# GpSimd scales the next block's columns only behind the second down product of the last group

### Which function is being tuned?

```python
h = rms_norm(x, norm_mix[i])
m = rms_norm(mem, norm_mem[i])
y_mix, xq = gla_branch(h, gla_w_in[j], gla_w_gate2[j], gla_b_gate[j], gla_out_gain[j])
y_mem = memory_cross_attention(xq, m, w_kv[i])
x = x + jnp.concatenate([y_mix, y_mem.astype(y_mix.dtype)], axis=-1) @ w_out[i]
x = x + sq_relu_mlp(rms_norm(x, norm_mlp[i]), w_up[i], w_down[i])
return rms_norm(x, final_norm)
```

### What was edited?

The scalings wait for one thing more: that TensorE has filled the second bank (pair 1) of product M5 in the last group. M5 is the second product in the order, and its end is interleaved with that of M1. Nothing else is changed.

```diff
                 def scale_columns():
                     pool.wait_ge(*read(n, "next rstd"))
+                    pool.wait_ge(*full(n, ("down", GROUPS - 1, "M5", 1)))
                     for k in range(KD):
                         if k % 2 == 0:
                             pool.wait_ge(*columns_loaded[k // 2].at(n, 0))
```

### What did one profiled run look like?

How to read it: one execution, slowest core, us unless ns; L and a number is a source line. 1 busy time by engine, 2 the same in 40 slices (tenths; PEclk the granted TensorE clock), 3 DMA queues, 4 the chain that set the end, 5 groups by cost and what they waited for, 6 DMA issues and landing times.

```text
span 2488.3 us, 34865 instructions
## 1 busy us (share of the span) xinstructions
PE 2459.6 (99%) x13020; PEld 2125.0 (85%) x13020; DVE 1869.7 (75%) x2779; ACT 1350.0 (54%) x2060; POOL 344.0 (14%) x328
## 2 busy tenths in 40 slices
PE   7999999999999999999999999999999999999998
PEld 7888888888788888888978888898888888889987
DVE  5677468778867887878766778877785677887777
ACT  5544354544554456556655445665565445556655
POOL 0044200000303320000020441000020143000000
PEclk9999999999999999999999999999999999999999
DMA  8422458777842143566552216355664212545555
GB/s 295 169 68 68 163 192 301 256 271 254 281 167 68 52 171 125 174 207 211 199 174 77 76 51 203 110 195 195 210 211 139 84 60 80 192 142 180 186 176 180
DMA packets 236741, 411.69 MB, mean 165 GB/s; under 512 B 10304, under 2 KB 142784, under 8 KB 227616
## 3 DMA queue, kind: packets, MB, share of 16 engines
q1 hardware_dynamic: 235952, 409.20, 48.3%
q10 hardware_dynamic: 624, 0.27, 0.0%
HBM read 365.39 MB, written 44.04 MB: 165 GB/s over the span
## 4 chain that ended last, share of the span: by engine, by line
PE 91%; DVE 4%; DMA 2%; issue 2%; ACT 1%; ACTq 0%; DVEq 0%; POOLq 0%; POOL 0%; SPq 0%
PE banks L2690 27%; PE banks L2692 26%; PE banks L2691 26%; PE banks L2865 3%; DMA raw<-w_mix 1%; DVE w_lo L2497 1%; PE banks L2844 1%; PE banks L2904 1%; PE banks L2908 1%; PE banks L2889 1%; PE banks L2821 1%; DVE u_lo L2408 1%; PE banks L2834 1%; PE banks L2920 1%; DVE c_parts L2541 1%
## 5 line engine op out<-in xcount | busy, mean ns | idle before, releaser
L2690 PE MATMUL banks<-h_hi,w_hi 128*128 128x512 f32 (+1 forms) x1728 | 606.0, 351 | 1.6 <-DVE h_lo L2300 0.7
L2692 PE MATMUL banks<-h_hi,w_lo 128*128 128x512 f32 (+1 forms) x1728 | 598.5, 346 | 0.0
L2691 PE MATMUL banks<-h_lo,w_hi 128*128 128x512 f32 (+1 forms) x1728 | 598.5, 346 | 0.0
L2497 DVE TENSOR_TENSOR w_lo<-raw,w_hi 128x1024 fp32r<-128x1024 f32 (+1 forms) x312 | 366.0, 1190 | 62.1 <-ACT w_hi L1626 61.9
L1626 ACT ACTIVATE w_hi<-raw 128x1024 fp32r<-128x1024 f32 (+1 forms) x312 | 300.5, 1003 | 173.8 <-DMA raw<-w_mix 76.4
L2690 PEld LDWEIGHTS banks<-h_hi,w_hi 128*128 128x128 f32 x1728 | 327.6, 190 | 42.1 <-issue 2.7
L2692 PEld LDWEIGHTS banks<-h_hi,w_lo 128*128 128x128 f32 x1728 | 327.4, 189 | 40.5
L2691 PEld LDWEIGHTS banks<-h_lo,w_hi 128*128 128x128 f32 x1728 | 327.7, 190 | 38.9
L2690 PE MATMUL banks<-w_hi,u_hi 128*128 128x512 f32 x896 | 351.0, 392 | 6.9 <-issue 3.6
L2691 PE MATMUL banks<-w_lo,u_hi 128*128 128x512 f32 x896 | 349.2, 390 | 0.0
L2692 PE MATMUL banks<-w_hi,u_lo 128*128 128x512 f32 x896 | 349.1, 390 | 0.0
(11 more groups left out here) (279 smaller groups left out, 4317.3 us busy)
## 6 DMA issues: line engine op xcount, KB each, us to landing
raw<-w_mix SPq DMA_DIRECT2D x64, 1024.0 KB, 4.8
raw<-in_gla_w_in SPq DMA_DIRECT2D x56, 1024.0 KB, 5.1
raw<-in_w_down SPq DMA_DIRECT2D x48, 1024.0 KB, 5.6
raw<-w_up_mix SPq DMA_DIRECT2D x72, 512.0 KB, 4.7
raw<-in_w_up SPq DMA_DIRECT2D x28, 1024.0 KB, 5.8
raw<-in_w_up SPq DMA_DIRECT2D x36, 512.0 KB, 4.1
raw<-w_out_mix SPq DMA_DIRECT2D x24, 512.0 KB, 4.3
xin<-in_w_down SPq DMA_DIRECT2D x11, 1024.0 KB, 5.0
```

The source lines that it names most:

```text
L2497: nc.vector.tensor_tensor(w_lo[:, i % 2, at], raw[:, i % 2, at], w_hi[:, i % 2, at].bitcast(F32), ALU.subtract).then_inc(lo_split.sem, 1)
L2690: after_chunk(pe.matmul(to, left[0], right[0], start=start, stop=False, skip_group_check=goes_on))
L2691: pe.matmul(to, left[0], right[1], start=False, stop=False, skip_group_check=goes_on)
L2692: return pe.matmul(to, left[1], right[0], start=False, stop=stop, skip_group_check=goes_on)
```

### How fast was the old version?

| what | before |
|---|---|
| time, median of 3 | 2483.25 us |
| profiled execution: its time, its span | 2490.13 us, 2488.3 us |
| TensorE matmul busy | 2459.6 us (99%) |
| VectorE busy | 1869.7 us (75%) |
| ScalarE busy | 1350.0 us (54%) |
| GpSimd busy | 344.0 us (14%) |
| granted TensorE clock, mean | 0.999 of full speed |
| chain that ended last | PE 91%, DVE 4%, DMA 2%, issue 2%, ACT 1% |
| scalings of next_x on GpSimd | 24 in the three blocks, 47.2 us busy, 2004 ns each |

### What happened to the run time?

New time over old: 1.0014, so close to no change.

The changed kernel took 2487.24 us (2483.83 to 2489.96, 22 runs) where the kernel before, run beside it, took 2484.22 us (2480.84 to 2486.67, 22 runs). The ratio is 1.0014, with a 95% interval of 1.0008 to 1.002: by the medians 3.0 us slower. The forecast range ended at 2484.2 us.

The account below looks back on a forecast made before the run. TensorE, 99% busy, was taken to bound the kernel. Removing waits of 0.69 + 0.6 = 1.3 us, with perhaps a third lost again, left about 1 us of gain: 2482.1 us, range 2480.3 to 2484.2 us.

Parts of the forecast that it names:

- the wait at the third product, M6, goes: Blocks 1 and 2: later scalings leave the split ahead of the addition at 1.22 us, removing waits of 0.69 and 0.6 us.
- I expect perhaps a third of the gain back there: Splits of the next products, now beside the moved scalings: a third of the 1.3 us lost, so about 1 us stays.
- in block 0 there is nothing to win: Block 0, behind the second product: no gain, since TensorE is busy 24.40 of 24.40 us.
- the later columns reach nobody in themselves: ScalarE reads the scaled columns some 10 us after the scalings began, so 3 us of delay should not reach it.
- The route to slower that it named: Two splits TensorE waits on, slowed by 1.1 us in each of three blocks: 6.6 us more, 2489.9 us.
- the likeliest class: Whole kernel: a time within 0.2% of the time before, given a chance of 0.93.

### Why was the prediction wrong?

**Main cause.** The changed kernel is 3.0 us slower because the change moved GpSimd's eight scalings of a block 3 to 5 us later (2.8 us in block 1, 4.8 and 4.6 us in blocks 0 and 2 of the first two profiles), onto VectorE's first two h_lo splits, which make the low part of the next block's scaled columns. Beside a scaling these take 3.48 us for the two instead of 1.40 us, and they stand ahead of an addition and of the split of the weights for which TensorE's sixth product of the group, M2, waits. TensorE then waits at M2 for 1.02, 1.40 and 1.03 us in the three blocks, and for 0.63 us at the fourth product, M3, in block 1. A profile of the kernel before on the same chip shows 0.81 us of idle time in the same stretches, one of the changed kernel 4.08 us, and the spans differ by 3.2 us; the runs of the two kernels there differ by 1.3 us in the medians and by 0.11% in the ratio, 2.7 us. About half of the wait in block 0 of that profile may be a late load of weights, by estimate; in the other profile of the changed kernel that load was early enough and the wait was 1.03 us. With the last two of eight scalings cut to 8 columns the h_lo splits took 1.40 us again in block 1 (2.44 us in the others), all three waits at M2 were gone, and the time was 2484.07 us against 2484.56 us before.

**Right: contention between GpSimd and VectorE costs TensorE time, and the wait at the third product, M6, goes.** The prediction read that a weight split slowed by the scalings delays the addition which frees M6's banks. With the scalings moved, that split took 1.22 instead of 2.31 us and the addition behind it came in time for M6. The gain was over-sized: 1.3 us was read from one execution, which took 2490.13 us, more than any timed run. A second profile of before had that wait in block 1 only, with 0.59 us.

**Wrong, the step that failed: "I expect perhaps a third of the gain back there".** This is the price, about 0.4 of 1.3 us, that the prediction set on the contention in its new place. It counted, among what the moved scalings would meet, only the splits of weights, and let their start, about 1 us earlier, pay for most of it. It did not look for the other work of VectorE in that stretch. The trace of before held it: the h_lo splits ran at 0.7 us each, from 1257.13, just 1.0 us after the last scaling ended at 1256.12, and VectorE was busy 19.64 of 20.00 us, so a delay of 3 us put them inside. Of the 2.1 us more that they then took, about 1 us found room: with one h_lo split slowed instead of two, no wait came up. The split of M2's weights, instead of starting 1 us earlier, started 1.0 us later (1260.62 after 1259.66 us in block 1). Measured, the loss at M2 and M3 was 4.1 us instead of about 0.4 us.

**Right as it stands, but not enough: "in block 0 there is nothing to win".** TensorE had no idle time there to win back, but nothing to win was read as nothing to change. Block 0 lost 1.03 us, as its scalings moved by 4.8 us (from 632.34 to 637.16), and not by the 3 us that the prediction took from block 1.

**Right: the later columns reach nobody in themselves.** The prediction held that 3 us of delay do not reach ScalarE, which reads the scaled columns; its "some 10 us" until then were 13.2 us in the trace. With the same wait and the scalings cut to 8 columns each, TensorE had no wait in any of the three stretches and the time was 2482.69 us, not above before. In the other direction, with the scalings in the old place but about 4 us longer, the h_lo splits took 3.23 us, the waits at M2 appeared (0.48, 0.86 and 1.62 us) and the time was 4.4 us above before by the medians, 0.12% by the ratio (0.03 to 0.21%).

**The route to slower that it named**, two weight splits slowed by 1.1 us in three blocks for 6.6 us, had the right mechanism, contention that follows the scalings. The larger part fell on the h_lo splits; of the weight splits, M3's in block 1 alone made TensorE wait. It was given a chance of 0.04 for over 0.2%; the measured 0.14% lies inside the likeliest class, and what missed is the range, whose top, 2484.2 us, lay 1 us above the time before that was then known and at that of the 22 runs beside the changed kernel.

**Left open.** With all the work kept and the two h_lo splits put behind M2's weight split, the waits at M2 went in blocks 1 and 2, but 0.56 us came up at the product after in block 2, and the time was 2486.25 us against 2484.56 us before, an interval that still holds no change: in this run the order on VectorE moved part of the wait rather than ending it. In block 0 of that execution and of two others M2's raw weights came late, and whether the change has a part in that was not tried.

### What carries over to other kernels?

When an engine's work is moved, list everything that the engine it contends with does in the new place, with the distance in time: here 1.0 us of distance was given up for a delay of 3 us. In a stretch in which the follower is 98% busy, contention comes back as a wait of the leader, even if the leader shows none now: here 2.1 us of slower splits became 1.0 to 1.4 us at M2. And before a wait of half a microsecond is put into a sum, set the profiled execution's own time against the timed runs: the first profile of the kernel before, at 2490.13 us, lay above all of them and had two such waits, the second, at 2482.83 us, lay below those beside it and had one.

### What did the hardware show?

The contention is selective. Beside GpSimd's scalings, which take 1.28 us alone and up to 2.4 us beside VectorE, a weight split goes from 1.22 to 2.3 us and an h_lo split from 0.74 to 1.79 us, while the addition of a bank to the residual keeps its 1.27 us for two, and ScalarE's high part of the same columns its 1.32 us for two. All 24 h_lo splits and all 24 scalings of the changed kernel in its second profile, by tile (count, then duration in ns, min/median/max, first and last start):

```profile
L2423 DVE SCALAR_TENSOR_TENSOR h_lo<-next_x,gain_mix,h_hi x24: 739/742/1787, 648.8 to 1875.6; 128x512 fp32r<-128x512 f32 x24
```
```profile
L1185 POOL TENSOR_TENSOR next_x<-next_x,xin x24: 1287/2252/2365, 637.5 to 1861.4; 128x512 f32<-128x512 f32 x24
```

The slowed instructions read two tensors from SBUF, the addition reads one of its two from a bank. The Trainium skill, "SBUF — State Buffer", section "Who interferes with whom", says that a VectorE instruction with two SBUF inputs contends with a GpSimd instruction that reads SBUF, and that one with at most one SBUF input, outside the two-port modes, does not. The traces agree on both halves: 0.74 to 1.79 us for the h_lo split, and 1.27 us for two additions either way. The Trainium skill, "SBUF — State Buffer", section "SBUF: two separate sides", calls what they contend for an exclusive lock, held for the whole instruction, and not a share of bandwidth; no run here separates the two.
